# A Fourier mix folded twice, with its tables and the next attention's inputs loaded earlier

**Trace summary.** How to read it: one execution, slowest core, us unless ns; L and a number is a source line. 1 busy time by engine, 2 the same in 40 slices (tenths; PEclk the granted TensorE clock), 3 DMA queues, 4 the chain that set the end, 5 groups by cost and what they waited for, 6 DMA issues and landing times. The chain is left out here.

```text
span 3782.1 us, 55906 instructions
## 1 busy us (share of the span) xinstructions
PE 3373.8 (89%) x21710; PEld 2815.8 (74%) x21711; DVE 1826.5 (48%) x4080; ACT 1324.7 (35%) x2919; POOL 1065.6 (28%) x1096
## 2 busy tenths in 40 slices
PE   6999999898999788699775998982999999999998
PEld 5777777676777566599542666771999999999997
DVE  3331233215888788422111993227555555555553
ACT  4111411115888611344200552221343343343342
POOL 3246423532213133344101432430211211212221
PEclk9999999999999899899887898985999999999999
DMA  5324332435543366232514442223666666666663
GB/s 161 91 90 141 124 89 81 134 95 158 161 137 97 104 243 203 75 98 80 173 24 73 88 70 101 101 93 105 201 204 208 219 203 204 220 201 207 216 207 105
DMA packets 467117, 528.20 MB, mean 140 GB/s; under 512 B 35108, under 2 KB 392324, under 8 KB 464806
## 3 DMA queue, kind: packets, MB, share of 16 engines
q1 hardware_dynamic: 422438, 462.48, 38.1%
q0 software_dynamic: 38288, 60.83, 7.5%
q10 hardware_dynamic: 6128, 1.32, 0.2%
HBM read 418.02 MB, written 106.52 MB: 139 GB/s over the span
## 5 line engine op out<-in xcount | busy, mean ns | idle before, releaser
L172 PE MATMUL bank<-w_hi,hT_hi 128*128 128x512 f32 x768 | 314.0, 409 | 0.3 <-POOL hT_lo L646 0.3
L173 PE MATMUL bank<-w_lo,hT_hi 128*128 128x512 f32 x768 | 306.0, 398 | 0.0
L174 PE MATMUL bank<-w_hi,hT_lo 128*128 128x512 f32 x768 | 305.9, 398 | 0.0
L1001 ACT ACTIVATE probs<-scores,rows 128x256 f32<-128x256 f32 (+1 forms) x576 | 258.7, 451 | 69.8 <-DVE rows L1037 66.9
L2615 ACT ACTIVATE e_sil<-bank 128x256 f32<-128x256 f32 x128 | 49.0, 383 | 493.1 <-PE bank L174 493.1
L1037 DVE CUSTOM_DVE_ANT_0 scores<-bank,band 128x256 f32<-128x256 f32 (+1 forms) x576 | 177.1, 363 | 63.9 <-PE bank L944 60.5
L2835 POOL DMA_INDIRECT out<-e_y,idx x32 | 51.0, 1593 | 472.5 <-DVE e_y L2800 467.7
L2662 DVE TENSOR_TENSOR e_hid<-e_sil,bank 128x256 f32<-128x256 f32 x128 | 53.4, 417 | 266.4 <-ACT e_sil L2615 266.4
L172 PEld LDWEIGHTS bank<-w_hi,hT_hi 128*128 128x128 f32 x768 | 147.0, 191 | 38.2 <-issue 7.2
L2813 POOL CAST e_hh<-e_hid 128x256 fp32r<-128x256 f32 x128 | 53.5, 418 | 422.4 <-DVE e_hid L2662 422.3
L174 PEld LDWEIGHTS bank<-w_hi,hT_lo 128*128 128x128 f32 x768 | 146.5, 191 | 34.7
(11 more groups left out here) (348 smaller groups left out, 10581.0 us busy)
## 6 DMA issues: line engine op xcount, KB each, us to landing
e_raw<-in_w_gate SPq DMA_DIRECT2D x64, 1024.0 KB, 5.2
e_raw<-in_w_up SPq DMA_DIRECT2D x64, 1024.0 KB, 5.9
e_raw<-in_w_down SPq DMA_DIRECT2D x64, 1024.0 KB, 5.3
w_raw<-in_w_in SPq DMA_DIRECT2D x48, 512.0 KB, 4.3
w_ada<-in_w_ada SPq DMA_DIRECT2D x48, 512.0 KB
s_o<-rows SPq DMA_DIRECT2D x288, 66.0 KB, 1.9
o_in<-s_o SPq DMA_DIRECT2D x48, 396.0 KB, 4.4
s_qkT<-qkT SPq DMA_DIRECT2D x48, 256.0 KB, 2.3
```

Source lines behind the costliest of these rows:

```text
L172: pe.matmul(out, left.hi, right.hi, start=start, stop=False)
L173: pe.matmul(out, left.hi, right.lo, start=False, stop=False)
L174: return pe.matmul(out, left.lo, right.hi, start=False, stop=stop)
L1001: end = w.e.activation(pr[:, h, lo:], sc[:, h, lo:], ACT.Exp, bias=row[:, P + h:P + h + 1], scale=-1.0, accum_out=row[:, P + 2 + h:P + 3 + h])
```

**Starting point.**

| | us |
| --- | --- |
| median of three executions | 3787.59 |
| profiled execution, its time | 3783.89 |
| profiled execution, its span | 3782.1 |
| TensorE busy | 3373.8 (89%) |
| VectorE busy | 1826.5 (48%) |
| ScalarE busy | 1324.7 (35%) |
| first table product of Fourier starts | 1865.2 |
| last output of Fourier written | 2028.3 |
| first score product of Attend2 starts | 2073.2 |

**Task.**

```python
def fourier_mix(u, w_f, b_f):
    B, S, _ = u.shape
    ug = u.reshape(B, S, N_FOURIER_GROUPS, HEAD_DIM).astype(jnp.float32)
    mixed = jnp.fft.fft2(ug, axes=(1, 3), norm="ortho").real.astype(u.dtype)
    y = jnp.einsum('bsgc,gcd->bsgd', mixed, w_f) + b_f
    return y.reshape(B, S, FOURIER_WIDTH)

def second_block(x, c, rel_bias, w_ada, ...):
    ...
        h = rmsnorm_2(x, norm_mix_g[l]) * (1.0 + sc1) + sh1
        proj = jnp.einsum('bsd,de->bse', h, w_in[l])
        u_f, q, k, v = jnp.split(proj, split_cols, axis=-1)
        q = rmsnorm_2(q.reshape(B, S, N_KV_HEADS, Q_PER_KV, HEAD_DIM), q_norm_g[l])
        k = rmsnorm_2(k.reshape(B, S, N_KV_HEADS, HEAD_DIM), k_norm_g[l])
        v = v.reshape(B, S, N_KV_HEADS, HEAD_DIM)
        y_f = fourier_mix(u_f, w_fourier[l], b_fourier[l])
        y_a = windowed_gqa(q, k, v, rel_bias, sink[l])
        mixed = jnp.einsum('bse,ed->bsd', jnp.concatenate([y_f, y_a], axis=-1), w_out[l])
        x = x + g1 * mixed
        h2 = rmsnorm_2(x, norm_ffn_g[l]) * (1.0 + sc2) + sh2
        x = x + g2 * expert_choice_moe(h2, w_router[l], w_gate[l], w_up[l], w_down[l])
```

**Patch.** The token transform is folded a second time. The tokens of the folded halves are taken apart into even and odd ones, and four 512 x 512 tables (cosine and sine, each of even and of odd tokens) take the place of two of 1024 x 1024. Each chunk has four products A, B, C, D; VectorE forms A+B, A-B, C+D, C-D and from them the four quarters of the output. The tables move to the memory that the raw weights of MixIn leave free, and are loaded during MixIn, after its first tiles. The memory layout of the later stages is changed so that k, v, the bias and the first two blocks of q have places beside Fourier's tiles; they are loaded at the start of Fourier: q and k by GpSimd's queue, v and the bias by SyncE's queue, ahead of chunks 2 and 3 of `u`.

```diff
-    n, k = np.arange(HALF, dtype=np.int64)[:, None], np.arange(HALF, dtype=np.int64)[None, :]
-    turn = 2 * np.pi * ((n * k) % S) / S
+    m, k = np.arange(BANK, dtype=np.int64)[:, None], np.arange(BANK, dtype=np.int64)[None, :]
+    turns = [2 * np.pi * (n * k % S) / S for n in (2 * m, 2 * m + 1)]
...
-        "t_dft_cos": np.cos(turn).astype(f),
-        "t_dft_sin": np.sin(turn).astype(f),
+        "t_dft": np.stack([np.cos(turns[0]), np.cos(turns[1]), np.sin(turns[0]), np.sin(turns[1])]).astype(f),
...
+                self.tables.dve_clear(w, self.w_lo, ND // 2)
...
+                if t == 3:
+                    self.tables.sp_load(w)
...
+    def dve_clear(self, w, split, n):
+        w.wait_ge(split, n)
+        w.e.memset(self.wf, 0.0).then_inc(self.clear.h, 1)
+        w.e.memset(self.rb[N_BUCKETS:N_BUCKETS + 1, :], 1.0).then_inc(self.clear.h, 1)
+
+    def sp_load(self, w):
+        io, done = self.core.io, self.loaded
+        w.wait_ge(self.clear, 2)
+        w.e.dma_start(self.chan[0], io["t_chan_cos"]).then_inc(done.h, 16)
+        w.e.dma_start(self.chan[1], io["t_chan_sin"]).then_inc(done.h, 16)
...
+        w.e.dma_start(self.rb[0:N_BUCKETS, :], io["rel_bias_2"]).then_inc(done.h, 16)
+        w.e.dma_start(self.hot, io["t_buckets"]).then_inc(done.h, 16)
+        for i in range(4):
+            w.e.dma_start(self.dft[i], io["t_dft"][i].rearrange("(t p) k -> p t k", p=P)).then_inc(done.h, 16)
...
+    def pool_load(self, w):
+        self.pool_q(w, 0, self.q01_in)
+        w.e.dma_start(self.kz[0], self.core.s_kT2[:, 0:HD, :]).then_inc(self.k_in.h, 16)
+        for to in range(2):
+            w.e.dma_start(self.kz[1][to * HD:(to + 1) * HD, :], self.core.s_kT2[1 - to, HD:2 * HD, :]).then_inc(self.k_in.h, 16)
+        self.pool_q(w, 1, self.q01_in)
+
+    def pool_q(self, w, b, done):
+        q_hi, q_lo = self.q_tiles[b % 2]
+        src = self.core.s_qT2[:, :, b * P:(b + 1) * P].rearrange("a (k p) t -> a p k t", p=P)
+        for g in range(NKV):
+            for to in range(2):
+                w.e.dma_start(q_hi[g][to * HD:(to + 1) * HD, :, :], src[0, g * HD:(g + 1) * HD]).then_inc(done.h, 16)
+        w.e.dma_start(q_lo, src[1]).then_inc(done.h, 16)
+
+    def sp_load(self, w, rows_st):
+        w.e.dma_start(self.v, self.core.s_v2.rearrange("(t p) c -> p t c", p=P)).then_inc(self.v_in.h, 16)
+        skew = bass.AP(self.core.s_bias.tensor, P - 1, [[4 * P - 1, P], [P * 4 * P, NH2], [1, SPAN]])
+        w.wait_ge(rows_st, 1)
+        w.e.dma_start(self.bias, skew).then_inc(self.bias_in.h, 16)
...
-        self.dft = [sb(f"f_dft{i}", [P, NH_T, HALF]) for i in range(2)]
         self.us = [sb(f"f_u{i}", [P, S]) for i in range(2)]
-        self.eo = (sb("f_e", [P, HALF]), sb("f_o", [P, HALF]))
+        self.eo = (sb("f_e", [P, 2, BANK]), sb("f_o", [P, 2, BANK]))
+        self.tok = [(sb(f"f_te{i}", [P, 2 * NB, P]), sb(f"f_to{i}", [P, 2 * NB, P])) for i in range(2)]
+        self.mid = sb("f_mid", [1, 2, P])
+        self.b, self.d = sb("f_b", [P, BANK]), sb("f_d", [P, BANK + 1])
+        self.ab, self.cd = sb("f_ab", [P, BANK]), sb("f_cd", [P, BANK])
+
+        self.frow = self.ab
...
     def pe_transform(self, w, c):
+
         te, to = self.tok[c % 2]
+        t, NB = self.t, self.NB
         w.wait_ge(self.act_out, self.act_at["fold", c])
...
+        for name, tile, first, table in (("D", to, NB, 3), ("B", te, NB, 1), ("C", to, 0, 2), ("A", te, 0, 0)):
+            bank = self.pe_bank(w, name, c)
+            if name == "A":
+                w.e.matmul(bank[:, :], self.mid[0:1, c % 2, :], t.alt, start=True, stop=False)
+            for n in range(NB):
+                end = w.e.matmul(bank[:, :], tile[:, first + n, :], t.dft[table][:, n, :],
+                                 start=n == 0 and name != "A", stop=n == NB - 1)
+            end.then_inc(self.prod[name].h, 1)
+            if name == "D":
+
+                bank = self.pe_bank(w, "half", c)
+                for n in range(NB):
+                    w.e.matmul(bank[:, 1:2], to[:, NB + n, :], t.altc, start=n == 0, stop=n == NB - 1)
+                for n in range(NB):
+                    w.e.matmul(bank[:, 0:1], te[:, n, :], t.altc, start=n == 0, stop=False)
+                w.e.matmul(bank[:, 0:1], self.mid[0:1, c % 2, :], t.alt[0:1, 0:1], start=False, stop=True).then_inc(self.half_prod.h, 1)
...
...
+            else:
+                self.act_second(w, c)
+
+    def act_second(self, w, c):
+        b, d = self.b, self.d
+        w.wait_ge(self.dve_out, self.dve_at.get(c - 1, 0))
+        w.wait_ge(self.prod["D"], c + 1)
+        w.e.activation(d[:, 0:BANK], self.banks[self.use["D", c] % 8][:, :], ACT.Copy).then_inc(self.act_out.h, 1)
+        w.wait_ge(self.half_prod, c + 1)
+        w.e.activation(d[:, BANK:], self.banks[self.use["half", c] % 8][:, 1:2], ACT.Copy).then_inc(self.act_out.h, 1)
+        w.wait_ge(self.prod["B"], c + 1)
+        w.e.activation(b[:, :], self.banks[self.use["B", c] % 8][:, :], ACT.Copy).then_inc(self.act_out.h, 1)
...
     def dve_fold(self, w, c):
         e, u, (ev, od) = w.e, self.us[c % 2], self.eo
         w.wait_ge(self.u_in[c % 2], c // 2 + 1)
-        w.wait_ge(self.tok_prod, c * (2 * self.NH_T // 4 + 1) - 1)
-        e.tensor_tensor(ev[:, 1:], u[:, 1:HALF], u[:, S - 1:HALF:-1], ALU.add)
-        e.tensor_tensor(od[:, 1:], u[:, 1:HALF], u[:, S - 1:HALF:-1], ALU.subtract)
-        e.tensor_copy(ev[:, 0:1], u[:, 0:1])
-        e.memset(od[:, 0:1], 0.0).then_inc(self.folded.h, 1)
+        w.wait_ge(self.tok_prod, c * 5 - 1)
+        for tile, op in ((ev, ALU.add), (od, ALU.subtract)):
+            e.tensor_tensor(tile[:, 0, 1:], u[:, 2:HALF:2], u[:, S - 2:HALF:-2], op)
+            e.tensor_tensor(tile[:, 1, :], u[:, 1:HALF:2], u[:, S - 1:HALF:-2], op)
+        e.tensor_copy(ev[:, 0, 0:1], u[:, 0:1]).then_inc(self.folded.h, 1)
 
     def dve_transform(self, w, c):
-        out, bias = self.mixT[:, c, :], self.bias[:, c:c + 1]
...
+        out, bias = self.mixT[:, c, :], self.t.bias[:, c:c + 1]
+        b, d, ab, cd = self.b, self.d, self.ab, self.cd
+        bank = lambda name: self.banks[self.use[name, c] % 8]
+        e, done = w.e, self.dve_out
+        w.wait_ge(self.rows_st, 1)
+        w.wait_ge(self.act_out, self.act_at["half", c])
+        w.wait_ge(self.prod["C"], c + 1)
+        e.tensor_tensor(cd[:, :], bank("C")[:, :], d[:, 0:BANK], ALU.add).then_inc(self.summed.h, 1)
+        e.tensor_tensor(d[:, 0:BANK], bank("C")[:, :], d[:, 0:BANK], ALU.subtract).then_inc(done.h, 1)
+        w.wait_ge(self.act_out, self.act_at["B", c])
+        w.wait_ge(self.prod["A"], c + 1)
+        e.scalar_tensor_tensor(ab[:, :], bank("A")[:, :], bias, b[:, :], ALU.add, ALU.add).then_inc(self.summed.h, 1)
+        e.scalar_tensor_tensor(b[:, :], bank("A")[:, :], bias, b[:, :], ALU.add, ALU.subtract).then_inc(done.h, 1)
         w.wait_ge(self.half_prod, c + 1)
-        w.e.tensor_scalar(out[:, HALF:HALF + 1], self.banks[self.use["half", c] % 8][:, 0:1], bias, None,
-                          ALU.add).then_inc(self.dve_out.h, 1)
+        w.wait_ge(self.summed, 2 * c + 2)
+        w.wait_ge(done, self.dve_at[c] - 1)
+        for k, op in ((BANK, ALU.subtract), (S - BANK, ALU.add)):
+            e.scalar_tensor_tensor(out[:, k:k + 1], bank("half")[:, 0:1], bias, d[:, BANK:], ALU.add, op)
+        e.tensor_tensor(out[:, 0:BANK], ab[:, :], cd[:, :], ALU.subtract)
+        e.tensor_tensor(out[:, S - 1:S - BANK:-1], ab[:, 1:], cd[:, 1:], ALU.add)
+        e.tensor_tensor(out[:, HALF:BANK:-1], b[:, :], d[:, 0:BANK], ALU.add)
+        e.tensor_tensor(out[:, HALF + 1:HALF + BANK], b[:, 1:], d[:, 1:BANK], ALU.subtract).then_inc(done.h, 1)
...
     def pool(self, w):
-        pass
+        self.windows.pool_load(w)
...
         self.sp_u(w, 0)
         self.sp_u(w, 1)
-        for i, name in enumerate(("t_dft_cos", "t_dft_sin")):
-            w.e.dma_start(self.dft[i][:, :, :], io[name].rearrange("(t p) k -> p t k", p=P)).then_inc(self.dft_in[i].h, 16)
         w.wait_ge(self.rows_out, 1)
-        w.e.dma_start(self.core.s_bias, self.frow[:, :].unsqueeze(1).broadcast_to([NH2, P, 4 * P])).then_inc(self.rows_st.h, 16)
+        w.e.dma_start(self.core.s_bias, self.frow[0:NH2, :].unsqueeze(1).broadcast_to([NH2, P, 4 * P])).then_inc(self.rows_st.h, 16)
+        self.windows.sp_load(w, self.rows_st)
         for c in range(2, self.NCH):
             self.sp_u(w, c)
...
-        self.bias = sb("w_bias", [P, NH2, SPAN])
-        self.q_tiles = [([sb(f"w_qhi{i}{g}", [P, QPK, P], F32R) for g in range(NKV)], sb(f"w_qlo{i}", [P, QPK, P], F32R))
-                        for i in range(2)]
-        self.raw = sb("wo_raw", [P, D])
-        self.kz = [sb(f"w_k{h}", [P, S], F32R) for h in range(NKV)]
-        self.v = sb("w_v", [P, NT, KVW])
+        self.bias, self.q_tiles, self.kz, self.v = windows.bias, windows.q_tiles, windows.kz, windows.v
+        self.raw = small[:, 0:D]
         self.sink = sb("w_sink", [P, NH2])
```

(148 more changed lines are left out.)

108 lines of the change are left out of this document (33 added, 75 removed).

**Predicted.** From 1839 to 2073 us only the Fourier mix and the second attention's loads run, so every microsecond taken there comes off the end. Savings of 108 us against losses of 19 us, net 89 to 98: 3693 us, range 3674 to 3712.

**After the run.** Faster: a run takes 1.8% less time than it did.

The changed kernel takes 3720.61 us (median of four executions, 3717.3 to 3727.54) beside 3789.06 us of the kernel before on the same chip: ratio 0.9822, 95% interval 0.9805 to 0.9839. It is 68 us faster, where 3693 us was forecast (range 3674 to 3712). The profiled execution is the slowest of the four (3727.54 us, span 3725.7 us), so its trace shows 56 us less than the trace of before (span 3782.1 us), not 68.

The account below looks back on a forecast made before the run.

Parts of the forecast that it names:

- table products: Fourier mix: the second fold halves the products with the tables, 122.8 us to about 61.
- head of the mix: Start of the Fourier mix: some 6 us shorter, as the tables are there when the stage starts.
- TensorE's wait before the first score product: Start of the second attention: the wait for k shrinks from 45 us to 3 or 4, 41 saved.
- VectorE's longer tail: Six or seven VectorE passes behind a chunk's last product, formerly two: 4 us more for folds 2, 3 and last chunk, 12 in all.
- wait before fold 2: Mix, chunk 2 of u behind bias-row store, v and bias load: wait stays or grows by about 6 us; VectorE's passes add 4.
- wait before fold 3: Mix: fold 3 stands behind VectorE's added passes, about 4 us more.
- input projection: Stage before the mix: four table loads, 4 MB in place of 8, vanish in it or cost a microsecond or two.
- 89 to 98: Forecast net gain of the whole change in us, from 108 us of savings and 19 us of losses.
- the head of the second attention: Between mix and first score product: TensorE's 45 us wait for k shrinks to 3 or 4, 41 saved.
- strongest way to end slower: Projection's stores held 85 us, attention's loads still costing 45 us inside Fourier: 3800 us; chance of slower by over 0.2%: 0.02.
- 85 us of held stores: Input projection, part of the feared slower case: small loads at 49 GB/s (4 MB) hold its stores for 85 us.

**Why the change gained 68 us and the prediction said 94.**

The main cause of the gain is the second fold: alone, with all loads where they were, it made the kernel 39 us faster (3748.5 us, ratio 0.9894). The 39 us include what it brings that the tables are 4 MB in place of 8. With the tables early as well the kernel took 3739.0 us (ratio 0.9875), and with the attention's loads early, which is the whole change, 3720.6 (0.9822). The main cause of the shortfall is a wait: TensorE stands 39.74 us before fold 2 (the channel products of chunk 2 of `u`), where it stood 19.43. `u` is held there by the store of the bias rows, 2 MB, which takes 51.8 us, and by the bias load, which is issued only behind it and ahead of `u`.

The prediction's terms beside the profiled executions, from the projection's gain load to the first score product (us):

| term | forecast | measured |
| --- | --- | --- |
| table products | -61 | -59.6 |
| head of the mix, to its first table product | -6 | -1.3 |
| TensorE's wait before the first score product: loads -41, VectorE's longer tail +4 | -37 | -39.8 |
| wait before fold 2: `u` +6, VectorE's longer tail +4 | +10 | +20.3 |
| wait before fold 3: VectorE's longer tail | +4 | +4.3 |
| input projection | +1 to 2 | +9.8 |
| the rest, about 1 us of it in each of folds 2 and 3, whose products ran at the low clock | - | +1.4 |
| sum | -88 to -89 | -65.0 |

So the forecast's own terms add up to 89 us and not to the 94 that it gave: the upper end of its "89 to 98" has no term behind it, and 3693 us takes the middle. Of the 26 us between 68 and 94, about 5 are this. The table explains 24 us; the traces and the medians don't agree better than by some microseconds, so it doesn't close exactly.

- **That the table products halve** was right: 122.8 us of them became 63.2, 59.6 less, where 61 were forecast.
- **That the head of the second attention goes** was right: from the end of the mix to the first score product 44.5 us became nothing measurable, where 41 less were forecast. But the loads weren't free: with them put back the kernel was only 18 us slower. The forecast's strongest way to end slower, that these loads cost their 45 us inside the mix, came about by half: the wait before fold 2 is 22 us longer with them than without.
- **That VectorE's longer tail costs about 4 us a fold** was right where TensorE waits for nothing else: before fold 3 it stands 6.92 us, where it stood 2.65. Before fold 2 the tail was covered by the wait for `u`, and the 4 us forecast for it there didn't come on top.
- **The step that failed is the price of the wait for `u` before fold 2, forecast to grow by 6 us, or by 10 with VectorE's tail.** It went from 19.43 to 39.74, by 20 us, and a second trace of the same mix has 41.22. The direction, and the store, v and the bias load as the transfers ahead of `u` had been named, but not priced one by one. The price of the store could have been read: the idle stretch of the trace before moved 49 GB/s at a DMA share of 0.45 (the 90 GB/s that the forecast gives beside it belong to the 10 us before, in which TensorE was mostly busy), and 2.1 MB at that rate are an estimated 43 us. With only `u` beside it the store took 45.5 us, beside the attention's loads 51.8. The bias load and `u` were issued only when it was done, at 1908, and `u` landed at 1932.7, 25 us later. With `u` issued ahead of v and the bias the kernel took 3698.9 us and the wait was 25.54 us. With the store also moved to another queue, and its row no longer in the tile that VectorE writes, it took 3686.3 us and the wait was 6.93 us, all of it VectorE's.
- **That the early tables cost the projection a microsecond or two** was too little. In the trace of the change it takes 291.1 us in place of 281.3, but one trace doesn't settle its size: in the five other traces with the same projection it takes 287.3 to 291.2, and with the tables loaded in the mix 281.3 and 284.6. So the cost is between 3 and 10 us. Behind 4 MB of tables in the queue one store of `u` held ScalarE for 9.1 us, and for 9.0 to 9.3 in the five others. With the tables spread over four tiles the trace showed 283.4 us, but the time was the same within scatter (3719.2 us). The 85 us of held stores that the forecast named as a danger didn't come.
- **That the head of the mix gets 6 us shorter** looks too much in the trace of the change (25.7 us became 24.4), but that is scatter in the main. There chunk 0 of `u`, issued at 1853.6, reached VectorE only at 1860.5, and the folds after it ran at a granted clock of 0.61 to 0.74. In six other traces with early tables, one of them with the very same mix, chunk 0 was used 4.6 to 4.7 us after the start of the mix in place of 6.9, and the head took 19.6 to 22.5 us, 3 to 6 less than before.

One cost was in nobody's account: from the first score product to the end the kernel took 1713.1 us in place of 1708.9, and 1712.5 to 1713.6 in the five other traces with the attention's loads early. Without them it took 1711.2 and, with the fold alone, 1710.5. Before has one trace only, and no run shows where this time goes.

The store was slow because of its shape, 8 rows of the tile written out 128 times each. With almost nothing beside it the DMA share stood at 0.47, and in the changed kernel at 0.51 to 0.54 from 1880 to 1908; from 128 partitions the same bytes to the same places took 15.0 us. The Trainium skill, "DMA: Bandwidth & Descriptors", section "Why a DMA increments its semaphore by 16 and not by 1", says that the number of DMA engines used is the largest up to 16 that divides the slowest dimension of both sides, here 8; by that rule, half of the engines stand idle, and the trace agrees (share 0.47 with almost nothing else on the way), as far as a share that stood at 1.16 with the fast store can count engines. The same page, section "Queues, rings and completion order", says that each engine takes the descriptors of one queue in their order. The runs agree: `u` issued ahead of v and the bias, with the row's tile no longer waited for, still needed 47.6 us behind the store, and at most 19.6 with the store on GpSimd's queue.

What stays open: which side of the store makes it slow, its tile or its place in DRAM; where the 4 us behind the first score product go; how much the early tables cost; and why, with the fast store, the bias load takes 41.6 us with a DMA share of 0.14 at its end.

**What to carry to other kernels.**

A load moved ahead is paid for in the queue that it moves into. List what stands before the transfer that the next stage waits for, price each item by the bandwidth of its own shape, and put what is needed first at the front or in another queue. Here a small tile that is written out many times left three times as fast once it lay on all 128 partitions. When arithmetic is halved, the load that hid behind it has to be halved or reordered too. The best of the runs (3686.3 us) has `u` first and the slow store in another queue; the fast store was not tried together with `u` first.

**What the runs showed of the hardware.**

- A store of 2 MB from 8 partitions ran at 49 to 51 GB/s and a DMA share of 0.47 with next to nothing beside it, and took 45.5 us; from 128 partitions it took 15.0 us, with 308 GB/s moved in all, other loads included.
- A load of 1 MB that took 7.0 us at its best in the changed kernel took 47.6 behind the slow store in the same queue. With the store in GpSimd's queue the two ran side by side: 19.6 us for `u` at the longest, 53.4 for the store.
- After its waits TensorE came back at a granted clock of 0.50, half speed. With the fast store, the first 16 products of fold 2 took 3.78 us after a wait of 27.85 us, and those of fold 3 also 3.78 after a wait of only 6.92; the products of the same shape in fold 1 took 2.05 us at a granted clock of 1.00.
- The same code differs from trace to trace. The input projection as it is in the changed kernel took 287.3 to 291.2 us over six traces; and its gain load, up to which no run changed anything, was issued between 1557.06 and 1565.74 in the nine traces. A term of a few microseconds can't be judged by one trace.
